# Input blends of a two-layer decoder trunk moved to the head of their own tile, with only the loads a tile ahead

**Profile.** One profiled execution on the slowest core, in us unless ns is written; L12 is line 12 of the kernel. 1 busy time (PEld: TensorE's weight loads), 2 busy tenths in 40 slices (PEclk: granted clock), 3 DMA queues, 4 the chain that ended last, 5 costly groups with the idle time before them and its releaser, 6 DMA issues.

```text
span 3376.5 us, 52501 instructions; the slowest of 8 cores (3333.0 to 3376.5 us)
## 1 busy us (share of the span) xinstructions
PE 2650.7 (79%) x15889; PEld 1441.6 (43%) x15889; DVE 1453.2 (43%) x3129; ACT 1323.4 (39%) x3276; POOL 819.7 (24%) x1286
## 2 busy tenths in 40 slices
PE   1667598799999849397888787989886656889698
PEld 0334355355554424144444443545443323444354
DVE  0234245355544426244444443444453223446555
ACT  1433254455445413144444442444344433443312
POOL 2322122222323210032322221222332332321000
PEclk7888799899999969698889898999997778899899
DMA  9269756634464597933334246262232211135622
GB/s 163 47 139 208 184 129 145 165 91 107 107 165 105 112 145 166 209 83 93 79 99 140 99 94 153 82 197 94 82 100 100 69 50 66 41 96 141 197 98 93
DMA packets 255407, 399.67 MB, mean 118 GB/s; under 512 B 72752, under 2 KB 176352, under 8 KB 245856
## 3 DMA queue, kind: packets, MB, share of 16 engines
q1 hardware_dynamic: 157104, 320.02, 29.7%
q0 software_dynamic: 98032, 76.29, 17.3%
HBM read 370.96 MB, written 127.66 MB: 148 GB/s over the span
## 4 chain that ended last, share of the span: by engine, by line
PE 53%; DMA 17%; ACT 10%; issue 8%; DVE 6%; POOL 5%; SPq 2%; ACTq 0%; DVEq 0%; POOLq 0%
PE FB L850 13%; PE MB L1061 13%; PE MB L1069 13%; PE BB L974 5%; DMA w_in_sb<-w_in 4%; DMA X<-x 3%; PE BB L916 2%; DMA wu<-w_up 2%; DMA hTm<-hp 2%; ACT h2r L1079 1%; PE BB L942 1%; PE BB L941 1%; DVE KC L1394 1%; DMA x<-xacc 1%; POOL ft L1689 1%
## 5 line engine op out<-in xcount | busy, mean ns | idle before, releaser
L1061 PE MATMUL MB<-hTm,wu 128*128 128x384 bf16 (+3 forms) x4608 | 741.1, 307 | 171.9 <-DMA hTm<-hp 126.6
L1069 PE MATMUL MB<-wd,uT 128*128 128x512 bf16 x2880 | 764.4, 394 | 49.3 <-DVE uT L1539 33.8
L850 PE MATMUL FB<-w_in_sb,hT 128*128 128x512 bf16 (+1 forms) x2504 | 601.4, 387 | 5.8 <-DVE hT L1356 3.5
L1061 PEld LDWEIGHTS MB<-hTm,wu 128*128 128x128 bf16 x4608 | 427.2, 101 | 411.9 <-issue 215.8
L1545 DVE TENSOR_TENSOR xacc<-MB,xacc 128x512 f32<-128x512 f32 x720 | 490.6, 687 | 199.7 <-PE MB L1069 196.0
L1314 ACT ACTIVATE uT<-MB 128x384 bf16<-128x384 f32 (+3 forms) x576 | 244.1, 426 | 790.0 <-PE MB L1061 788.3
L1539 DVE TENSOR_TENSOR uT<-uT 128x384 bf16<-128x384 bf16 (+3 forms) x576 | 249.7, 435 | 685.9 <-ACT uT L1314 684.1
L1069 PEld LDWEIGHTS MB<-wd,uT 128*128 128x128 bf16 x2880 | 273.0, 101 | 328.0 <-issue 108.9
L850 PEld LDWEIGHTS FB<-w_in_sb,hT 128*128 128x128 bf16 x2504 | 252.8, 103 | 273.1 <-issue 67.3
L1094 ACT ACTIVATE ft<-FB,sstat 128x512 f32<-128x512 f32 x135 | 92.7, 687 | 404.9 <-PE FB L850 404.5
L916 PE MATMUL BB<-tq,KC 128*32 128x32 bf16 (+3 forms) x688 | 84.1, 209 | 182.8 <-DVE KC L1394 182.6
(11 more groups left out here) (204 smaller groups left out, 3432.4 us busy)
## 6 DMA issues: line engine op xcount, KB each, us to landing
wu<-w_ub SPq DMA_DIRECT2D x128, 512.0 KB, 4.0
wd<-w_db SPq DMA_DIRECT2D x64, 1024.0 KB, 5.9
X<-x SPq DMA_DIRECT2D x53, 512.0 KB, 5.3
xp<-X SPq DMA_DIRECT2D x45, 512.0 KB, 4.0
xacc<-xp SPq DMA_DIRECT2D x43, 512.0 KB, 5.3
x<-xacc SPq DMA_DIRECT2D x32, 512.0 KB, 4.2
w_ub<-w_up POOLq DMA_DIRECT2D x32, 512.0 KB, 11.6
w_db<-w_dn POOLq DMA_DIRECT2D x16, 1024.0 KB, 10.4
```

What stands on the lines that cost most here:

```text
L850: ins = e.matmul(FB[fb % 2][:, 0:c1 - c0], lhsT=hT[:, kc, :], rhs=w_in_sb[:, kc, c0:c1], start=(kc == 0), stop=(kc == 7))
L1061: ins = e.matmul(MB[m % 3][:, 0:ntok], lhsT=wu[:, kc, f0:f0 + 128], rhs=hTm[:, kc, s['c0']:s['c0'] + ntok], start=(kc == 0), stop=(kc == 7))
L1069: ins = e.matmul(MB[m % 3][0:np_, :], lhsT=uT[s['ui']][:, fc, s['off']:s['off'] + np_], rhs=wd[:, fc, half * 512:(half + 1) * 512], start= ...
```

**Timings so far.**

| | before |
|---|---|
| time, median of 3 runs | 3379.27 us (3369.78 to 3557.95) |
| profiled execution, its time and span | 3377.57 us, span 3376.5 us (core 2, the slowest; all cores 3333.0 to 3376.5) |
| busy share PE, PEld, DVE, ACT, POOL | 79%, 43%, 43%, 39%, 24% |
| chain that ended last, by engine | PE 53%, DMA 17%, ACT 10%, issue 8%, DVE 6%, POOL 5% |
| mean granted TensorE clock, core 2 | 0.893 of full speed |
| PE busy, 1385 to 1660 us | 202.46 of 275 us, granted clock 0.84 |
| PE busy, 1660 to 1800 us | 120.96 of 140 us, granted clock 0.93 |
| PE busy, 2660 to 2930 us | 178.90 of 270 us, granted clock 0.82 |

**Reference program.**

```python
def trunk(x, k_bufs, v_bufs, states, pos0, n_prefix_valid, attn_norm, w_in, ...):
    for l in range(DEPTH):
        h = rms_norm(x, attn_norm[l])
        mix, nk, nv, ns = mixer(h, k_bufs[l], v_bufs[l], states[l], ...)
        x = x + jnp.einsum('ble,ed->bld', mix, w_o[l])
        h = rms_norm(x, mlp_norm[l])
        u = jnp.square(jax.nn.relu(jnp.einsum('bld,df->blf', h, w_up[l])))
        x = x + jnp.einsum('blf,fd->bld', u, w_down[l])
        ...
    return rms_norm(x, final_norm), jnp.stack(new_ks), jnp.stack(new_vs), jnp.stack(new_ss)
...
def mixer(h, ...):
    proj = jnp.einsum('bld,de->ble', h, w_in_l)          # 1024 -> 2816
    q_a, k_a, v_a, q_h, f_h, i_h, g_h = jnp.split(proj, splits, axis=-1)
    ...
    att_out = window_attention(q_a, k_full, v_full, n_prefix_valid, sinks_l)
    ...
    o, S_fin = hgrn2_recurrence(q_in, k_in, v_in, log_f, s0)
    hg_out = (rms_norm(o, out_norm_l) * gate).reshape(B, L, HG_VAL_WIDTH)
    mix = jnp.concatenate([att_out.astype(h.dtype), hg_out.astype(h.dtype)], axis=-1)
    return mix, new_k, new_v, S_fin.astype(s0.dtype)
```

**Modification.** Step LX keeps the loads (and what the sample tiles do in it). VectorE's blend becomes a step BLEND of its own, put in at the head of the tile's own F, where it was in the LX of one tile before. GpSimd's scaling becomes a step XS, put in at the end of F of the tile before (or at the head of its own F, where that has not been reached), where it was in LX too. The instructions and their waits are the same.

```diff
--- before.py
+++ after.py
@@ -150,6 +150,7 @@
     ready = set()
     stored = {}
     loaded = set()
+    scaled = set()
     win_proj = [None] * 6
     wo_fw = [None, None]
     h2_last = [None]
@@ -347,12 +348,23 @@
                     add('ONB', t)
             if t['smp']:
                 add('CKC', t)
+            scale_x(k)
+            if t['blend'] == 'dve':
+                add('BLEND', t)
+
+        def scale_x(k):
+
+            if k in loaded and k not in scaled and tiles[k]['part'] == 3 and not tiles[k]['smp']:
+                scaled.add(k)
+                add('XS', tiles[k])
 
         def Fg(k):
             yield from start_F(k)
             if not tiles[k]['smp']:
                 want_x(k + 1)
             yield from F(tiles[k])
+            if k + 1 < n:
+                scale_x(k + 1)
 
         def switch_w(k):
             if k + 1 < n and tiles[k + 1]['l'] != tiles[k]['l']:
@@ -1512,14 +1524,15 @@
                             en.wait_ge(xp_st[t['xs']], t['xfree'])
                             en.wait_ge(h2_rdy, t['xfree'])
                         e.memset(xt[64:128, :], 0.0).then_inc(x_ms.h, x_ms.up(t['k']))
-                    elif t['blend'] == 'dve':
-                        en.wait_ge(x3_ld, t['k'])
-                        en.wait_ge(c_rest, 'all')
-                        if t['part'] == 3:
-                            en.wait_ge(x_sc, t['k'])
-                        else:
-                            en.wait_ge(x_ld[t['xs']], t['k'])
-                        e.scalar_tensor_tensor(out=xt[:], in0=X[3][:], scalar=mA, in1=xt[:], op0=ALU.mult, op1=ALU.add).then_inc(x_bl.h, x_bl.up(t['k']))
+                elif kd_ == 'BLEND':
+                    xt = xtile(t)
+                    en.wait_ge(x3_ld, t['k'])
+                    en.wait_ge(c_rest, 'all')
+                    if t['part'] == 3:
+                        en.wait_ge(x_sc, t['k'])
+                    else:
+                        en.wait_ge(x_ld[t['xs']], t['k'])
+                    e.scalar_tensor_tensor(out=xt[:], in0=X[3][:], scalar=mA, in1=xt[:], op0=ALU.mult, op1=ALU.add).then_inc(x_bl.h, x_bl.up(t['k']))
                 elif kd_ == 'FIN':
                     slot, np_ = s['slot'], rows(t)
                     xt = xacc[0:np_, slot, :]
@@ -1771,7 +1784,8 @@
                         if t['part'] == 3:
                             en.wait_ge(x_bl, mixed[NA + 1 + NM + NA - NM - 1]['k'])
                         e.dma_start(out=X[3][:].bitcast(BF16).rearrange("p (j d) -> p j d", j=NSMP), in_=ck[t['sl']].rearrange("j k d -> k j d")).then_inc(kc_ld.h, kc_ld.up(t['k'], 16))
-                    elif t['part'] == 3:
+                elif kd_ == 'XS':
+                        xt = xtile(t)
                         en.wait_ge(c_rest, 'all')
                         en.wait_ge(x_ld[t['xs']], t['k'])
                         e.tensor_scalar(out=xt[:], in0=xt[:], scalar1=mB, scalar2=None, op0=ALU.mult).then_inc(x_sc.h, x_sc.up(t['k']))
```

**Outcome.** The kernel now needs 3.2% less time.

The changed kernel takes 0.9683 of the time before (95% interval 0.9621 to 0.9746): 107 us less than the 3380.5 us measured beside it, or 3273 us. The profiled execution took 3266.43 us. (Two of its four executions had one die at a lower clock and took 3431.56 and 3526.0 us; the ratio leaves them out.)

What follows compares the result with a forecast made beforehand. VectorE's standing still was taken to bound the kernel where the change acts. 150 us of idling removed, less 50 for new waits, plus 30 for faster matmuls, less 40 hidden, left about 90 us: 3290 us, range 3240 to 3345.

Steps and rivals of the forecast that it cites:

- 150 of 171 us of idling: VectorE before the blends: 171 us of idling, of which the two first tiles of their parts keep perhaps 20, leaving 150.
- some 50 us for new waits: Statistics and transposes wait for the blend, in part for scaling: about 2 us in 11 tiles, 3 us in 10.
- 30 us for matmuls that run faster: Projection matmuls after the pauses: faster ones give back 1.7 us in about 19 tiles, some 30 us.
- another 40 us off: VectorE's catching up is partly hidden behind matmuls already, so 40 us come off the gain.
- The strongest way to a slower kernel: Projection chain held anyway by GpSimd and ScalarE; no idling regained, blend and scaling come on top: about 3435 us.

**Why the prediction was right, and where its terms were not.**

**The main cause is VectorE's standing still, not the blend.** Before, the blend of the next tile stood in VectorE's program right behind the issue of that tile's loads. VectorE works in order, so everything behind the blend (statistics, evictions of the MLP, copies for the recurrence) waited, mostly 5 to 13 us a tile (1.56 to 21.85 in all), for data that none of it needed, and TensorE ran dry: up to 17.64 us in a tile of part 3, against 4.15 and 2.32 us after the change. With the change, VectorE's idle time before the blends fell from 171.1 to 21.3 us, and TensorE's wait for VectorE's copies for the recurrence (KC) from 182.6 to 48.3 us. When only the wait was put back, with the blend left at its new place, the kernel went from 0.9683 to 0.9945 of the time before; when in part 3 the wait for GpSimd's scaling was put back as well, to 0.9994 (0.9963 to 1.0024). That is the whole gain within the noise: some 88 us for the wait for the loads (0.9945 less 0.9683, of 3380 us) and some 17 us for the wait for the scaling (0.9994 less 0.9945), out of 107; the intervals of these ratios are 9 to 21 us to either side. While VectorE goes on standing still, moving the blend gains nothing that can be measured.

The Trainium skill, PSUM — Partial Sum Buffer, section "Engine vs sequencer instructions", says that the queues of ScalarE, VectorE and GpSimd are strict FIFO. The trace agrees: in the tile of part 3 the copies for the recurrence, 0.21 us the first, began 14.02 us after the end of the step ahead of the blend, though they need nothing of what the blend waited for.

**Step by step.** The prediction took 150 of 171 us of idling as removed, with some 20 us left in the first tiles of the two parts. This held: 21.3 us were left, 20.2 of them before a single blend.

It took some 50 us for new waits, since the transposes now wait for the blend. This held in size as a wait: TensorE idles 54.3 us before the transposes in 18 tiles, until the blend. In time it is probably worth less: without blend and scaling the kernel took 0.9594, some 30 us less than with them, and 26 us of the wait stood before the matmuls on KC instead (74.4 against 48.3 us).

It gave back 30 us for matmuls that run faster once the pauses are gone. This term was mis-sized. TensorE's busy time fell by 9 us (2637.1 to 2627.8, mean of the eight cores; 6 us on core 3). The projections took 14.0 us less (597.4 to 583.4) and the matmuls on KC 3.7 us less (83.9 to 80.2), but the transposes, which now stand behind a pause, 7.9 us more (85.1 to 93.0). The pauses were shortened and not removed, and in part 3 the eight projection matmuls behind them still take 3.41 us, as in this stretch of the chain after the change (start us, us, what):

```profile
2666.93 0.40 issue
2667.86 1.15 DVE KC L1406 x2
2669.26 2.15 PE BB L928 x16
2671.40 3.41 PE FB L862 x8
...
2676.62 1.73 PE FB L862 x8
```

It took another 40 us off because VectorE's catching up was thought to be partly hidden behind matmuls. Whether that was too much depends on where 26 us are counted. Of the 150 us of VectorE's idling that went, 134 us show as a shorter wait of TensorE for KC, so that 16 us were hidden, if the new waits count with all their 54 us. In the kernel without blend and scaling that wait is only 108 us shorter, so that 42 us were hidden, if the new waits count with the 28 us that are left of them. Both are estimates from these rows. Either way about 70 us come off where the prediction took off 90, and 9 us are given back where it gave 30: the sum of the terms as measured is 89 us, again the 90 that were forecast. Two errors of some 20 us cancelled, so the closeness of the sum is in part luck. The measured gain is 107 us; by the profiles the other 18 us lie in further waits of TensorE, which neither a term of the prediction nor a run separates.

**The other side.** The strongest way to a slower kernel was that GpSimd and ScalarE hold the projection chain anyway, so that nothing of the idling would be regained. It did not happen: 107 us were regained. With GpSimd's scaling alone at its old place, GpSimd stood still for 132.8 us and the time stayed at 0.9689.

**Both parts carry it.** With the change in part 1 alone the kernel took 0.9865 (0.9820 to 0.9909) of the time before, some 46 us less, and part 3 gives the other 61 us or so. The gain of part 1 is not given back in part 2. In part 3 a tile gains more: between the same events of core 3, seven tiles went from 395.50 to 344.50 us with 251.78 and 251.43 us of matmuls in them, and the eleven tiles of part 1 with what stands around them from 806.20 to 761.00. The wait for the scaling, worth some 17 us, is one reason. That TensorE had less other work there (busy for 64% of the stretch, against 76% in part 1) would be another, which no run isolates.

**What to carry to other kernels.**

To load a tile ahead is not to compute a tile ahead: in an in-order program, emit the loads early and the first instruction that consumes them late, or everything queued behind it waits for the transfer. Look in the trace for idle time "until DMA" on an engine that is not the bottleneck, and ask what stood behind that instruction and who waited for it: here 171 us of it on an engine 43% busy were worth 107 us. Then price what is left at the new place, since a consumer at the head of its own tile is a new wait (54.3 us of TensorE here, of which about half seems to have cost time).

**What the runs showed that was not expected.**

An engine's standing still can be dear on one engine and free on another in the same tiles: 132.8 us of GpSimd behind the same loads cost nothing measurable (0.9689 against 0.9683), while VectorE's wait for the loads cost 88 us.

A pause that is cut to less than half need not bring faster matmuls behind it. The 17.64 us pause in part 3 became 4.15 and 2.32 us with eight transposes between them, and the eight matmuls that follow still took 3.41 us. They have 512 columns each, so that is 4096 columns at 1.20 a nanosecond, TensorE's level of 1.2 GHz; eight of the same shape took 1.73 us a few microseconds later (2.37 a nanosecond), at 2.4 GHz. The transposes went the other way: behind their new pause eight took 1.94 us instead of 1.04. The granted clock of seven tiles of part 3 rose only from 0.80 to 0.85.
